# Prompt attention: value products scaled by transposed reciprocals in place of normalised weights

## The chip, the cores and the metric

One core of a Trainium2 chip runs one launch of the kernel. The metric is the time of an execution on the device in microseconds (us), smaller is better. Three runs of the kernel before gave 2717.93, 2722.41 and 2722.72 us.

## What is computed

The reference is one inference step of a two-layer decoder trunk for a prompt of 1024 tokens and eight samples of one token, all in float32. Layer 0 is a matrix-memory mixer with a pooling mixer, layer 1 a multi-head latent attention; each is followed by a squared-ReLU MLP. The change touches the prompt's attention in layer 1 alone (`mla_attend`, causal, 8 heads, the same for every block of 128 queries):

```python
s = (einsum(q_lat, keys_c) + einsum(q_pe, keys_pe)) * MLA_SCALE
s = where(k_pos <= q_pos, s, -inf)
pr = softmax(s, axis=-1)
o = einsum('bhts,bsr->bthr', pr, keys_c)      # then heads = o x w_uv per head
```

The kernel projects keys and values per head, so a head's output is softmax(s) x V, with V of 128 columns a head.

## The kernel before, in words

The program is written engine by engine: each engine has its own list of instructions, and semaphores order them. Stages follow one another, with `phase_end` (every engine drains and meets the others) between them. The prompt attention runs over four pairs of heads: `pair(0)` is written out, pairs 1 to 3 are a hardware loop. A pair begins with the projections of queries, keys and values; then come 16 steps m, eight query blocks t = m % 8 for each of two heads h. Step m works on the lower triangle only: 128 queries against (t+1) x 128 keys.

- TensorE: `scores(m)` writes the scores of a step into two PSUM banks (banks 0 and 1 for even m, 2 and 3 for odd), five float32 products for each 512 columns. It waits for the exponential of step m-2 (`att_e`). `transposes(m)` turns the weights, block by block, into banks 4 and 5 in groups of up to four blocks; a group waits until the group two before has been copied out (`att_pt`). `values(c)` multiplies the transposed weights of the two steps 2c and 2c+1 with V into the first 256 columns of bank 6 or 7. The order on TensorE is scores(0), then for each m: scores(m+1), transposes(m) and, at even m from 2 on, values(m/2 - 1); values(7) stands at the end.
- VectorE: `maxima(m)` adds the causal mask to the last block (line 1623) and takes the negated row maximum (line 1625). `normalise(m)` waits for the exponential, takes the reciprocal of the row sums (line 1632) and multiplies the weights by it in SBUF (line 1634). `output(c)` copies the 256 columns of a value product to the output tile `oT` (line 1640). The order is maxima(m), normalise(m) and, at odd m from 3 on, output((m-3)/2); output(7) at the end.
- ScalarE: `exps(m)` computes the exponential of scores minus maximum into `pr[m % 2]` and the row sums into `den` (line 1111; the trace shows the second part as the read of an accumulator). `copies(m)` moves the transposed groups from PSUM into `PT` (line 1119). The order is exps(0), exps(1), copies(0), exps(2), copies(1), exps(3) and so on: copies(m-1) stands behind exps(m).
- SP loads the weights of the next pair when the projections of a pair are through, and POOL gathers the first cache pages of the next stage at the end.

Line 2153 is the transposes, 2163 and 2165 the value product, 2140 to 2144 the scores. Line 2225, in the next stage (the samples), transposes two blocks in the same way. Tiles in the trace: `Z` holds weights, values and `PT`, `M` the small columns (`nmx`, `den`, `rden`) and further tiles, `cst` the identity and the mask, `G` the output.

Of the kernel before, what the change touches and what calls it, by code (L numbers as in the profile page):

```python
# [14 lines left out]
ds = bass.ds  # L15

P = 128
# [3 lines left out]
NS = 8  # L21
T = SEQ + NS
# [25 lines left out]
HA = 8  # L48
# [3 lines left out]
NPT = SEQ // P  # L52
# [76 lines left out]
def build(nc, a, o):  # L129
    with ExitStack() as ctx:  # L130
# [5 lines left out]
        def sem(name):  # L136
            if name not in sems:
                sems[name] = ctx.enter_context(nc.semaphore(name))
            return sems[name]
# [146 lines left out]
        qps = tm(HA // 2, 2, NS)  # L286
        nmx, den, rden = (tm(2) for _ in range(3))
        rsin = [M[:, 2 * T:3 * T], M[:, 4 * T:5 * T]]
# [6 lines left out]
        qsm = tm(2, NS)  # L295
        tm_at = 7 * T + 4 * P + 2 * HA * NS + HA // 2 * NS * 3 + 6 + 2 * NS * HA + 2 * NS
        ltok = [M[:, tm_at + T:tm_at + T + KVR + ROPE], W[:, SLOTS * D - KVR - ROPE:SLOTS * D]]
# [905 lines left out]
        def _(dve):  # L1203
# [377 lines left out]
            def pair(i):  # L1581
# [46 lines left out]
                def normalise(m):  # L1628
                    n = i * 16 + m
                    L = (m % NPT + 1) * P  # L1630
                    dve.wait_ge(sem("att_e"), n + 1)
                    dve.reciprocal(rden[:, m % 2:m % 2 + 1], den[:, m % 2:m % 2 + 1]).then_inc(sem("att_rd"), 1)
                    dve.wait_ge(sem("att_rd"), n + 1)
                    dve.tensor_scalar(pr[m % 2][:, 0:L], pr[m % 2][:, 0:L], rden[:, m % 2:m % 2 + 1], None, ALU.mult)\  # L1634
                       .then_inc(sem("att_p"), 1)

                def output(c):
                    dve.wait_ge(sem("att_pv"), i * NPT + (c + 1))
                    t = 2 * c % NPT
                    dve.tensor_copy(oT[:, ds(i * 2 + 2 * c // NPT, 1), t * P:(t + 2) * P], bank[6 + c % 2][:, 0:2 * P].unsqueeze(1))\  # L1640
                       .then_inc(sem("att_o"), 1)

# [141 lines left out]
        def _(pe):  # L1784
# [291 lines left out]
            def pair(i):  # L2076
# [70 lines left out]
                def transposes(m):  # L2147
                    pe.wait_ge(sem("att_p"), i * 16 + (m + 1))
                    for g, (first, count) in enumerate(GROUPS[m % NPT]):
# [7 lines left out]
                def values(c):  # L2157
# [4 lines left out]
                    for k in range(t + 1):  # L2162
                        pe.matmul(bank[6 + c % 2][:, 0:2 * P], v[:, k, :], PT[c % 2][:, k, :, :].rearrange("p a t -> p (a t)"),  # L2163
                                  start=(k == 0), stop=False)
                    pe.matmul(bank[6 + c % 2][:, P:2 * P], v[:, t + 1, :], PT[c % 2][:, t + 1, 1, :], start=False, stop=True)\
                        .then_inc(sem("att_pv"), 1)

# [178 lines left out]
```

## Time and profile before

| | |
|---|---|
| runs | 2717.93, 2722.41, 2722.72 us; median 2722.41 |
| profiled execution | 2724.61 us, of which the profile's span is 2722.8 us |
| mean granted TensorE clock | 0.985 of full speed |
| TensorE matmuls, busy | 2615.7 us, 96% of the span |
| VectorE busy | 1129.1 us, 41% |
| ScalarE busy | 591.9 us, 22% |
| GpSimd (POOL) busy | 803.2 us, 30% |

The profile is that of one execution. PE is TensorE's matmul row and PEld its weight loads, DVE is VectorE, ACT ScalarE; times are in us unless marked ns. The ends of matmuls are modelled and they overlap, so the spacing of two starts says what one costs in a stream, and not its listed duration. The granted clock is a share of 2.4 GHz. "<-" in a row names the instruction that released the wait.

### The profile page before, as it was taken

The numbers are of one execution on the slowest core, as the hardware profiler recorded it, in microseconds if no ns is written. First come the engines' busy times: TensorE is split into PE (matmuls) and PEld (weight loads), VectorE is DVE, ScalarE is ACT, GpSimd is POOL, SyncE is SP. The second block draws the span as 40 slices with busy tenths as digits, with TensorE's granted clock in tenths as the row PEclk, the third lists the DMA queues.
The fourth block names the chain that finished last, engine by engine and source line by source line (L and its number), as shares of the span: only waits on it lengthen the run. The fifth ranks groups of instructions, "written<-read, shape, count | busy, mean of one in ns | idle before, by whom it ended". The sixth has DMA issues, their size and how long they took to land.

```text
span 2722.8 us, 42429 instructions
## 1 busy us (share of the span) xinstructions
PE 2615.7 (96%) x16925; PEld 2440.4 (90%) x16925; DVE 1129.1 (41%) x2061; ACT 591.9 (22%) x1306; POOL 803.2 (30%) x432
## 2 busy tenths in 40 slices
PE   8999689999999999999998997998999999999998
PEld 8999656999999999999677776777999999999998
DVE  4446833422222222254535444556752222222224
ACT  3003521210111011131334333452221011101113
POOL 1005601433333333323000001334543333333330
PEclk9999899999999999999999999999999999999999
DMA  3124301211111111111100002882211111111101
GB/s 97 48 71 136 105 20 31 78 47 47 46 46 46 46 46 46 39 54 28 39 1 20 19 6 110 280 281 64 67 48 47 47 46 46 46 46 47 47 30 62
DMA packets 191165, 168.60 MB, mean 62 GB/s; under 512 B 16036, under 2 KB 180134, under 8 KB 186829
## 3 DMA queue, kind: packets, MB, share of 16 engines
q1 hardware_dynamic: 172926, 115.33, 14.5%
q0 software_dynamic: 7584, 41.98, 4.5%
q10 hardware_dynamic: 10551, 9.83, 1.1%
q8 instruction: 73, 1.20, 0.2%
q14 instruction: 31, 0.25, 0.0%
HBM read 157.97 MB, written 9.36 MB: 61 GB/s over the span
## 4 chain that ended last, share of the span: by engine, by line
PE 87%; DVE 8%; issue 2%; ACT 1%; PEld 1%; DMA 1%; ACTq 0%; PEldq 0%; SPq 0%; DVEq 0%
PE psum L1997 27%; PE psum L2013 26%; PE psum L509 9%; PE psum L1834 8%; PE psum L2037 3%; PE psum L2200 3%; PE psum L2163 2%; PE psum L2290 2%; PE psum L2212 1%; DVE M L1625 1%; PE psum L2235 1%; DVE Zr L432 1%; PE psum L2153 1%; DVE Z L1634 1%; PEld psum L1790 1%
## 5 line engine op out<-in xcount | busy, mean ns | idle before, releaser
L1512 DVE TENSOR_TENSOR X<-psum,X 128x344 f32<-128x344 f32 x384 | 197.7, 516 | 472.6 <-PE psum L2013 472.6
L1997 PE MATMUL psum<-Gr,Mr 128*128 128x344 f32 x1536 | 368.7, 322 | 8.9 <-DVE Zr L432 8.9
L2013 PE MATMUL psum<-Zr 128*128 128x344 f32 x2304 | 365.9, 320 | 1.2 <-DVE X L1512 1.2
L2013 PE MATMUL psum<-Zr,Mr 128*128 128x344 f32 x2304 | 365.7, 320 | 0.0
L1997 PE MATMUL psum<-Gr,Zr 128*128 128x344 f32 x1536 | 365.4, 320 | 0.0
L2013 PEld LDWEIGHTS psum<-Zr 128*128 128x128 f32 x2304 | 363.4, 188 | 1.5 <-DVE X L1512 1.5
L2013 PEld LDWEIGHTS psum<-Zr,Mr 128*128 128x128 f32 x2304 | 363.5, 188 | 0.0
L1040 ACT ACTIVATE Zr<-M 128x344 fp32r<-128x344 f32 x192 | 94.4, 492 | 1180.1 <-DVE M L1500 1180.1
L774 POOL TENSOR_TENSOR Mr<-W,ones 128x1024 fp32r<-128x1024 f32 x72 | 138.5, 1923 | 587.6 <-PE psum L1997 217.0
L774 POOL TENSOR_TENSOR Zr<-W,ones 128x1024 fp32r<-128x1024 f32 x75 | 144.4, 1925 | 517.6 <-PE psum L2013 232.8
L1997 PEld LDWEIGHTS psum<-Gr,Mr 128*128 128x128 f32 x1536 | 267.7, 189 | 9.8 <-DVE Zr L432 9.5
L1997 PEld LDWEIGHTS psum<-Gr,Zr 128*128 128x128 f32 x1536 | 266.0, 188 | 0.0
L1997 PE MATMUL psum<-Zr,Mr 128*128 128x344 f32 x768 | 246.6, 321 | 0.0
L1997 PE MATMUL psum<-Zr 128*128 128x344 f32 x768 | 245.7, 320 | 0.0
L1834 PE MATMUL psum<-Gr,Wr 128*128 128x344 f32 (+1 forms) x1008 | 241.2, 321 | 1.5 <-DVE Wr L1235 1.2
L1500 DVE SCALAR_TENSOR_TENSOR M<-psum,rstd 128x344 f32<-128x344 f32 x192 | 99.1, 516 | 323.3 <-PE psum L1997 323.1
L509 PE MATMUL psum<-Z,W 128*128 128x344 f32 x768 | 223.3, 453 | 2.3 <-DVE Mr L1591 1.7
L509 PEld LDWEIGHTS psum<-Z,W 128*128 128x128 f32 x768 | 145.5, 190 | 78.6 <-DVE Mr L1591 2.2
L1503 DVE TENSOR_TENSOR Zr<-M,Zr 128x344 fp32r<-128x344 f32 x192 | 124.5, 649 | 181.8 <-ACT M L1041 181.8
L776 POOL TENSOR_TENSOR Zr<-W,Zr 128x1024 fp32r<-128x1024 f32 x75 | 186.6, 2488 | 5.9
L776 POOL TENSOR_TENSOR Mr<-W,Mr 128x1024 fp32r<-128x1024 f32 x72 | 181.8, 2525 | 5.6
L1834 PEld LDWEIGHTS psum<-Gr,Wr 128*128 128x128 f32 (+1 forms) x1008 | 170.4, 183 | 5.9 <-DVE Wr L1235 1.8
(363 smaller groups left out, 3545.9 us busy)
## 6 DMA issues: line engine op xcount, KB each, us to landing
W<-in_w_up SPq DMA_DIRECT2D x64, 512.0 KB, 4.1
W<-in_w_down SPq DMA_DIRECT2D x64, 512.0 KB, 3.5
W<-in_w_in SPq DMA_DIRECT2D x26, 512.0 KB, 4.0
W<-in_w_out SPq DMA_DIRECT2D x20, 512.0 KB, 3.9
Z<-in_x_prompt SPq DMA_DIRECT2D x8, 512.0 KB, 6.8
M<-kq_scratch ACTq DMA_DIRECT2D x8, 512.0 KB, 4.5
out_y_p<-Z SPq DMA_DIRECT2D x8, 512.0 KB
M<-decay_scratch SPq DMA_DIRECT2D x6, 512.0 KB, 3.8
```

The costliest lines, as they stand in the source:

```text
L509: mm = pe.matmul(out, w, rhs(k), start=(k == 0), stop=(k == len(weights) - 1))
L774: pool.tensor_tensor(wh, raw, ones[:, 0:1].to_broadcast([P, D]), ALU.mult).then_inc(sem("mlp_hi"), 1)
L776: pool.tensor_tensor(wl, raw, wh.bitcast(F32), ALU.subtract).then_inc(sem("mlp_split"), 1)
L1040: act.activation(hh[layer][:, m, blk(b)], rt[v % 2], ACT.Square).then_inc(sem("mlp_hh"), 1)
L1500: dve.scalar_tensor_tensor(out=rt[v % 2], in0=bank[v % DBANKS][:, 0:TB], scalar=0.0, in1=rstd[:, blk(b)], op0=ALU.max, op1=ALU.mult).then_ ...
L1503: dve.tensor_tensor(hl[layer][:, m, blk(b)], rs[v % 2], hh[layer][:, m, blk(b)].bitcast(F32), ALU.subtract)\
L1512: dve.tensor_tensor(x[:, m, blk(b)], bank[v % DBANKS][:, 0:TB], x[:, m, blk(b)], ALU.add)\
L1834: mm = pe.matmul(bank[v % DBANKS][0:rows, 0:TB], w[:, k, 0:rows], r[:, k, blk(b)], start=(k == 0 and c == 0), stop=(k == KD - 1 and c == 2))
L1997: mm = pe.matmul(bank[v % DBANKS][:, 0:TB], w[:, k, :], r[:, k, blk(b)], start=(k == 0 and c == 0), stop=(k == KD - 1 and c == 2))
L2013: mm = pe.matmul(bank[v % DBANKS][:, 0:TB], w[:, k, :], r[:, k, blk(b)], start=(k == 0 and c == 0), stop=(k == KH - 1 and c == 2))
L2037: mm = pe.matmul(bank[v % DBANKS][:, 0:TB], w_[:, k, :], r[:, k, blk(b)], start=(k == 0 and c == 0), stop=(k == KD - 1 and c == 2))
L2200: mm = pe.transpose(bank[t % 4][:, k * P:(k + 1) * P], src, ident)
```

## The change

The weights are transposed as the exponential leaves them. `normalise(m)` keeps the reciprocal only, into one of four columns `rden` (two before), and `transposes(m)` waits for the exponential itself. Behind the two steps' value product TensorE waits for the second reciprocal and transposes both columns, each broadcast over 128 columns, into columns 256 to 511 of the same PSUM bank: the reciprocals then stand as rows over all partitions. `output(c)` copies the product to SBUF, waits for that copy, and multiplies it in place by the rows in PSUM.

```diff
--- before.py
+++ after.py
@@ -284,7 +284,8 @@
         qlat = tm(2, HA, NS)
         qpr = tm(HA // 2, NS)
         qps = tm(HA // 2, 2, NS)
-        nmx, den, rden = (tm(2) for _ in range(3))
+        nmx, den = (tm(2) for _ in range(2))
+        rden = tm(4)
         rsin = [M[:, 2 * T:3 * T], M[:, 4 * T:5 * T]]
         rtmp = M[:, 3 * T:4 * T]
         oT = gx
@@ -293,7 +294,7 @@
         wuv_pair = W[:, 4 * 2 * HQ + 4 * P:4 * 2 * HQ + 8 * P].rearrange("p (k n) -> p k n", k=2)
         olat = tm(2, NS * HA)
         qsm = tm(2, NS)
-        tm_at = 7 * T + 4 * P + 2 * HA * NS + HA // 2 * NS * 3 + 6 + 2 * NS * HA + 2 * NS
+        tm_at = 7 * T + 4 * P + 2 * HA * NS + HA // 2 * NS * 3 + 8 + 2 * NS * HA + 2 * NS
         ltok = [M[:, tm_at + T:tm_at + T + KVR + ROPE], W[:, SLOTS * D - KVR - ROPE:SLOTS * D]]
         assert tm_at + T + KVR + ROPE <= M_COLS and 4 * 2 * HQ + 8 * P + T <= SLOTS * D - KVR - ROPE
         qrope = [MR[:, tm_at:tm_at + T], WR[:, 4 * 2 * HQ + 8 * P:4 * 2 * HQ + 8 * P + T]]
@@ -1627,18 +1628,16 @@
 
                 def normalise(m):
                     n = i * 16 + m
-                    L = (m % NPT + 1) * P
                     dve.wait_ge(sem("att_e"), n + 1)
-                    dve.reciprocal(rden[:, m % 2:m % 2 + 1], den[:, m % 2:m % 2 + 1]).then_inc(sem("att_rd"), 1)
-                    dve.wait_ge(sem("att_rd"), n + 1)
-                    dve.tensor_scalar(pr[m % 2][:, 0:L], pr[m % 2][:, 0:L], rden[:, m % 2:m % 2 + 1], None, ALU.mult)\
-                       .then_inc(sem("att_p"), 1)
+                    dve.reciprocal(rden[:, m % 4:m % 4 + 1], den[:, m % 2:m % 2 + 1]).then_inc(sem("att_rd"), 1)
 
                 def output(c):
                     dve.wait_ge(sem("att_pv"), i * NPT + (c + 1))
                     t = 2 * c % NPT
-                    dve.tensor_copy(oT[:, ds(i * 2 + 2 * c // NPT, 1), t * P:(t + 2) * P], bank[6 + c % 2][:, 0:2 * P].unsqueeze(1))\
-                       .then_inc(sem("att_o"), 1)
+                    out = oT[:, ds(i * 2 + 2 * c // NPT, 1), t * P:(t + 2) * P]
+                    dve.tensor_copy(out, bank[6 + c % 2][:, 0:2 * P].unsqueeze(1)).then_inc(sem("att_p"), 1)
+                    dve.wait_ge(sem("att_p"), i * NPT + (c + 1))
+                    dve.tensor_tensor(out, bank[6 + c % 2][:, 2 * P:4 * P].unsqueeze(1), out, ALU.mult).then_inc(sem("att_o"), 1)
 
                 for m in range(16):
                     maxima(m)
@@ -2145,7 +2144,7 @@
                     mm.then_inc(sem("att_s"), 1)
 
                 def transposes(m):
-                    pe.wait_ge(sem("att_p"), i * 16 + (m + 1))
+                    pe.wait_ge(sem("att_e"), i * 16 + (m + 1))
                     for g, (first, count) in enumerate(GROUPS[m % NPT]):
                         gi = GBASE[m] + g
                         wait(pe, "att_pt", i * GPAIR + (gi - 1))
@@ -2162,8 +2161,12 @@
                     for k in range(t + 1):
                         pe.matmul(bank[6 + c % 2][:, 0:2 * P], v[:, k, :], PT[c % 2][:, k, :, :].rearrange("p a t -> p (a t)"),
                                   start=(k == 0), stop=False)
-                    pe.matmul(bank[6 + c % 2][:, P:2 * P], v[:, t + 1, :], PT[c % 2][:, t + 1, 1, :], start=False, stop=True)\
-                        .then_inc(sem("att_pv"), 1)
+                    pe.matmul(bank[6 + c % 2][:, P:2 * P], v[:, t + 1, :], PT[c % 2][:, t + 1, 1, :], start=False, stop=True)
+                    pe.wait_ge(sem("att_rd"), i * 16 + (2 * c + 2))
+                    for j in range(2):
+                        mm = pe.transpose(bank[6 + c % 2][:, (2 + j) * P:(3 + j) * P],
+                                          rden[:, (2 * c + j) % 4:(2 * c + j) % 4 + 1].to_broadcast([P, P]), ident)
+                    mm.then_inc(sem("att_pv"), 1)
 
                 scores(0)
                 for m in range(16):
```

## Rows read from the trace of the kernel before

**Rows 1.** From the page: the chain that ended last, by engine.

```profile
PE 87%; DVE 8%; issue 2%; ACT 1%; PEld 1%; DMA 1%; ACTq 0%; PEldq 0%; SPq 0%; DVEq 0%
```

**Rows 2.** Windows, one attention stretch each: start:end, length, busy (count), PEclk, DMA.

```profile
1350.15:1406.44 56.29, 49.58 (x273) 42.10 (x274) 29.49 (x71) 22.75 (x57) 0.00 (x0) 0.97 0.09 24
1444.72:1501.16 56.44, 49.57 (x272) 41.81 (x273) 29.48 (x71) 22.38 (x56) 0.00 (x0) 0.97 0.09 24
1539.61:1595.78 56.17, 48.20 (x272) 40.72 (x273) 29.49 (x71) 22.39 (x56) 0.00 (x0) 1.00 0.09 23
1634.22:1691.58 57.36, 50.46 (x272) 42.68 (x272) 29.80 (x71) 22.39 (x56) 5.01 (x6) 0.94 0.20 80
```

**Rows 3.** Groups 1340 to 1700: busy, mean ns, idle before, releaser.

```profile
L2153 PE MATMUL psum<-cst,Z 128*128 128x128 f32 x288 | 45.6, 286 | 25.1 <-DVE Z L1634 25.1
...
L1634 DVE TENSOR_SCALAR Z<-Z,M 128x128 f32<-128x128 f32 (+3 forms) x64 | 33.5, 523 | 2.2
```

**Rows 4.** Timeline, step 8 of the third pair: start, length, engine, line, operation.

```profile
1565.12 1.06 ACT L1119 COPY Z<-psum 128x512 f32<-128x512 f32 x2
...
1566.24 3.29 PE L2163 MATMUL psum<-Z 128*128 128x256 f32 x14
```

**Rows 5.** Timeline, steps 0 to 2 of the third pair.

```profile
1541.72 0.16 DVE L1632 RECIPROCAL M<-M 128x1 f32<-128x1 f32 x1 [0.68 <-ACT Z L1111]
1541.92 0.29 DVE L1634 TENSOR_SCALAR Z<-Z,M 128x128 f32<-128x128 f32 x1
1542.12 0.29 DVE L1623 TENSOR_TENSOR psum<-psum,cst 128x128 f32<-128x128 f32 x1
...
1543.51 0.16 DVE L1632 RECIPROCAL M<-M 128x1 f32<-128x1 f32 x1 [0.63 <-ACT Z L1111]
...
1543.97 0.29 DVE L1623 TENSOR_TENSOR psum<-psum,cst 128x128 f32<-128x128 f32 x1
...
1545.37 0.19 ACT L1111 ACTIVATION_READ_ACCUMULATOR Z<-psum,M 128x1 f32 x1
...
1546.35 0.54 PE L2153 MATMUL psum<-cst,Z 128*128 128x128 f32 x3 [0.64 <-DVE Z L1634]
```

**Rows 6.** Timeline, step 4 of the third pair.

```profile
1551.13 0.20 ACT L1111 ACTIVATION_READ_ACCUMULATOR Z<-psum,M 128x1 f32 x1
...
1551.23 0.58 ACT L1119 COPY Z<-psum 128x512 f32<-128x512 f32 x1
...
1552.24 0.76 PE L2153 MATMUL psum<-cst,Z 128*128 128x128 f32 x5 [0.82 <-DVE Z L1634]
```

**Rows 7.** Timeline, steps 14 and 15 of the third pair.

```profile
1585.77 0.85 ACT L1119 COPY Z<-psum 128x512 f32<-128x512 f32 x2
...
1586.92 0.98 PE L2153 MATMUL psum<-cst,Z 128*128 128x128 f32 x7 [0.68 <-DVE Z L1634]
...
1589.90 0.38 PE L2165 MATMUL psum<-Z 128*128 128x128 f32 x2
...
1590.62 1.09 PE L2153 MATMUL psum<-cst,Z 128*128 128x128 f32 x8 [0.34 <-DVE Z L1634]
```

**Rows 8.** Timeline, the output copy and mask of step 8, third pair.

```profile
1563.71 0.42 DVE L1640 COPY G<-psum 128x256 f32 x1
...
1564.11 0.30 DVE L1623 TENSOR_TENSOR psum<-psum,cst 128x128 f32<-128x128 f32 x1
```

**Rows 9.** Timeline of TensorE in the sample stage, two transposes.

```profile
1746.48 0.38 PE L2225 MATMUL psum<-cst,M 128*128 128x128 f32 x2
1746.69 1.04 PE L2200 MATMUL psum<-cst,Z 128*128 128x128 f32 x8
```

**Rows 10.** From the page: a sum of PSUM and SBUF on VectorE.

```profile
L1512 DVE TENSOR_TENSOR X<-psum,X 128x344 f32<-128x344 f32 x384 | 197.7, 516 | 472.6 <-PE psum L2013 472.6
```

**Rows 11.** Line 1640: ns minimum/median/maximum, first and last start.

```profile
L1640 DVEq FUSED_REGOPS  x24: 57/57/81, 1454.1 to 1691.8; - x24
```

**Rows 12.** Window in the fourth attention stretch, columns as in rows 2.

```profile
1636.10:1642.80 6.70, 5.86 (x18) 4.68 (x19) 4.03 (x12) 1.98 (x9) 0.00 (x0) 0.51 0.42 174
```

## The prediction, before the change was run

> **What bounds the kernel now.** I read the page's chain first: it lies on TensorE for 87% of the span [rows 1], so an edit of VectorE's work pays only where TensorE stands still for it. The diff touches one stage, the prompt attention, which runs four times, once for each pair of heads. The windows of the four stretches (first score matmul to the next projection, or to the end of the last product) come next: 56.29, 56.44, 56.17 and 57.36 us, 226.3 in all, 8% of the span [rows 2]. The clock column is 1.00 in the third, 0.97 and 0.94 elsewhere, so I take the third as the clean pattern. Third, the groups of that stage: TensorE sat idle for 25.1 us before the transposes of line 2153, all of it put down to the normalising multiply of line 1634, 64 of them, 33.5 us of VectorE's time [rows 3]. So the removed work is on the path, and these 25.1 us, with a little that the weight copies hold up, are the most that the change can give. Last, I walked the timeline of the clean pair.
>
> Call a step m (0 to 15: two heads of eight query blocks; m%8+1 key blocks wide). On TensorE the order is scores(m+1), transposes(m) and, at even m from 2 on, the value product of two steps. The even transposes wait: mask, maximum, exponential, reciprocal, multiply, transposes is a chain of latencies. Most odd ones come behind values and scores and find their weights ready.
>
> **What is removed.** The multiply, and the reciprocal as a link of the chain: transposes(m) will follow the last part of the exponential, the read of its accumulator. For the signal from ScalarE to TensorE I allow 0.06 us, as from the end of the copies (1565.12 + 1.06) to the value product (1566.24) [rows 4].
>
> Steps 0 to 2. VectorE runs in order, so the next mask now follows the reciprocal. Mask(1) started at 1542.12; the reciprocal ends at 1541.72 + 0.16 = 1541.88, 0.24 earlier. Mask(2) started at 1543.97, where the reciprocal ends at 1543.67: another 0.30. So exp(2) ends at 1545.02 and not at 1545.56, and transposes(2) start at 1545.08, not at 1546.35: 1.27 us won [rows 5].
>
> Step 4. The accumulator read ends at 1551.33: transposes at 1551.39 and not at 1552.24, 0.85. The fifth transpose needs the PSUM bank that the copy of step 3 frees (1551.23 + 0.58, and 0.06): 1551.87, where four transposes at 0.11 would be through at 1551.83. I keep 0.81 [rows 6]. Step 12 has the same shape.
>
> Step 14. Here a wait takes the place of the removed one. ScalarE runs copies(m-1) behind exp(m), and the first four transposes need the first copy of step 13. It starts at 1585.77 and takes 0.58 as in [rows 6], so they start at 1586.41 and not at 1586.92: 0.51, less than the chain alone would give [rows 7]. Step 6 has the same shape.
>
> Step 8. Here I expect a loss. Its value product waits for the second copy of step 7, which is queued behind exp(8), which waits for mask(8). Before, mask(8) at 1564.11 came right behind the copy of the output at 1563.71 [rows 8]. Now the product comes two transposes later (0.25, counted below), and the output is copy, wait, multiply: 0.53 longer (below). 0.53 lost.
>
> Step 10 has step 2's width. The chain alone gives 1546.35 - 1545.62 = 0.73 [rows 5]; I take off 0.12 for the longer output ahead of its mask, an estimate from the step's own slack: 0.61.
>
> Step 15. Its transposes at 1590.62 could issue right behind the value product, whose last two matmuls start at 1589.90 and take 0.22: 0.50 won before the new transposes are counted [rows 7].
>
> The other steps give nothing. Sum for a pair: 1.27 + 0.81 + 0.51 - 0.53 + 0.61 + 0.81 + 0.51 + 0.50 = 4.49 us.
>
> **What is added on TensorE.** Eight times a pair, behind a value product: a wait on reciprocals that were done a step before (at the last product, in the same step, under 2 us of work), and two transposes of 128 columns. The nearest rows are two transposes behind met waits in the sample stage: they start at 1746.48 and the next block at 1746.69, 0.21 [rows 9]. I take 0.25. No row shows a weight load that reads one column 128 times. The low end is 0.21, and not less, since two loads and two streams are issued in any case. The high end is 0.5: the 0.38 that the row lists from first start to last end, and 0.12 to start again. I stay near the low end, since the row has the same instruction, tile and type. All of it lies on TensorE's path: 8 x 0.25 = 2.0 us a pair.
>
> A single transpose of the stage lists 286 ns [rows 3], but overlaps with the next: eight take 1.09 [rows 7]. The Trainium skill (TensorE: Matmul & The Clock Gate, Part 4: PE-mode transpose) puts one at about 275 ns in a kernel's context. That agrees with the listed mean here and not with the spacing. Were it the price in the stream, two would be 0.55, a pair 4.49 - 4.4, and the change worth nothing.
>
> **What is added on VectorE.** A product of 256 PSUM columns with SBUF, in place, 32 times. Such an operation on 344 columns takes 516 ns [rows 10] and the copy of 256 takes 0.42 [rows 8], so 0.42 to 0.52; I take 0.43, near the row of the same width. With the wait for its own copy (0.04, as from the reciprocal's end at 1541.88 to the multiply at 1541.92, [rows 5]) and one more address register step (57 ns, [rows 11]) it is 0.53. That lies beside TensorE's work except at steps 8 and 10, counted above, and at the very end, where the next stage waits until all engines have drained, so 0.53 once. VectorE's load falls from 33.5 us [rows 3] to 32 x 0.43 = 13.8, which pays nothing by itself.
>
> Edits with one answer: rden's two more columns move later tiles by 8 bytes (no row prices that; nothing, or some ns either way). SP's weight loads for the next pair start at the end of the projections and don't move; POOL's gathers wait for the last scores and come a little earlier. The upper half of banks 6 and 7, where the new rows go, had no other use in the stage.
>
> **Clock.** In the fourth stretch TensorE idled for step 0's chain, and from 1636.1 to 1642.8 the granted clock was 0.51, the 1.2 GHz level [rows 12]. That stretch is 1.2 us longer than the third; the first two are 0.1 and 0.3 longer [rows 2]. If shorter idle times keep the clock up, these 1.6 us come back. If it falls as before and the removed idle time no longer hides it, then by the mean clock (0.03, 0.03 and 0.06 short of 56 us each) up to 1.7, 1.7 and 3.4 us of work are late, 5.2 more than today. I take zero, between -1.6 and +5.2.
>
> **Sum.** 4.49 - 2.0 = 2.49 a pair, 10.0 in four, less 0.5 at the end: 9.5 us. The profiled execution took 2724.6 (span 2722.8), so 2715.1. The median of the runs is 2722.4, 2.2 below it: 2712.9, say 2713.
>
> **Rivals.**
> A. The forecast: 2713; with the unknowns 2710 to 2718. Chance 0.64.
> B. Two transposes in the stream cost about 0.5, because the wait or the one-column load breaks the pipelining: 4 x (4.49 - 4.0) - 0.5 = 1.5 us gained, 2721. For it: no row has a broadcast weight load. Against: [rows 9]. Chance 0.21.
> C. Slower. Place: behind the last value matmul of each product. The wait lets the stream run empty, and each transpose is alone in the array: three times the 0.286 of a single one [rows 3] is 0.86. It decides from (4.49 - 0.13) / 8 = 0.55 on. Price: 32 x 0.86 - 4 x 4.49 + 0.5 = 10.1 us longer, 2732.5. Against it: the transposes of [rows 9] stand behind waits too. Chance 0.08.
> D. The clock falls in every pair for as long as in the fourth (6.7 us) and nothing hides it: 3.35 each, 13.4 less the 1.6 paid today, so 11.8 - 9.5 = 2.3 us longer, 2724.7. For it: the stage keeps little slack. Against: ahead of that point there will be less idle time, not more. Chance 0.07. The Trainium skill (same page, same part) says that transposes don't engage the full clock, which would favour D; here the third stretch ran at 1.00 with 72 transposes among its 272 matmuls [rows 2].
> That the multiply wasn't on the path is excluded by the releaser in [rows 3].
>
> **How the numbers follow.** A is the likeliest: 2713. A change of under 0.2% (5.4 us, about what a measurement can tell here) ends above 2717; of A's 0.64 some 0.02 lie there. Faster: 0.62. Same: B, D and that rest, 0.30. Slower: C, 0.08. The range goes from 2707 (transposes at 0.21, the clock kept up, 2 us of scatter) to 2722, which takes in B and leaves out C and most of D.
>
> **What would show it.** Right: four stretches near 53.7; the idle time before the transposes down to some 10 us and put down to the exponential and the copies; the two new transposes 0.21 to 0.28 from first start to the next block; mask(8) behind the output. Wrong: a gap at the new wait (B, C), a clock column below 0.94 (D), or stretches still at 56.

## The result, and the profile after

The changed kernel takes 2705.77 us (median of four runs, 2703.68 to 2708.81), the kernel before beside it 2720.17 (four runs, 2717.30 to 2722.72). The ratio is 0.9942, 95% interval 0.9927 to 0.9957: faster by 0.6%, 14.4 us between the medians. The forecast was 2713, between 2707 and 2722. The direction was right; the gain was forecast as 9.5 us and is about half as much again, and the time lies below the range. Of all the runs that stood beside the experiments, 94 of the kernel before have a mean of 2721.0, and 10 of the changed kernel 2706.3.

The profiled run of the changed kernel took 2708.81 us, its span is 2707.0. First the windows of its four attention stretches, as in [rows 2]: start:end, length, busy time of TensorE, its weight loads, VectorE, ScalarE and GpSimd (count), granted TensorE clock, DMA share, GB/s. Here and in all windows below, the fourth reaches to the first matmul of the next stage; by that measure the fourth of the kernel before is 58.19, not 57.36.

```profile
1350.54:1404.26 53.72, 50.78 (x288) 43.82 (x289) 24.71 (x62) 22.64 (x57) 0.00 (x0) 0.97 0.09 25
1442.71:1496.71 54.00, 51.01 (x288) 43.97 (x289) 24.87 (x62) 22.31 (x56) 0.00 (x0) 0.97 0.10 25
1535.16:1589.08 53.92, 50.91 (x289) 43.85 (x290) 24.88 (x62) 22.31 (x56) 0.00 (x0) 0.97 0.09 24
1627.51:1682.79 55.28, 51.06 (x289) 43.73 (x289) 25.85 (x65) 22.32 (x56) 4.76 (x6) 0.97 0.21 83
```

About 2.5 us less in each, with 16 more matmuls. The groups of the stage, 1340 to 1700 us, say where it came from. Columns as in [rows 3]; line 2152 is the transposes of the weights (2153 before), 2167 the new transposes of the reciprocals, 1640 the new multiply.

```profile
L2152 PE MATMUL psum<-cst,Z 128*128 128x128 f32 x288 | 45.1, 284 | 8.3 <-ACT Z L1112 4.5 <-ACT Z L1120 3.0
...
L1640 DVE TENSOR_TENSOR G<-psum,G 128x256 f32 (+1 forms) x32 | 13.6, 424 | 1.1
...
L2167 PE MATMUL psum<-cst,M 128*128 128x128 f32 x64 | 12.2, 273 | 0.0
...
L2167 PEld LDWEIGHTS psum<-cst,M 128*128 128x128 f32 x64 | 8.0, 138 | 0.0
```

The 25.1 us that TensorE stood idle before the transposes [rows 3] are 8.3, and what ends them is no longer VectorE but the exponential (line 1112) and the copies (line 1120): near the 10 us and the two releasers that were forecast. Before the new transposes there is no idle time at all, so the wait on the reciprocals holds nothing up, and rivals B and C are out. A weight load that reads one column 128 times lists 138 ns, the ordinary one of line 2152 143.

What the new transposes cost in the stream is seen in a stretch of TensorE's timeline (start, length, what, count; the last row is the next block of scores):

```profile
1542.02 0.38 PE L2164 MATMUL psum<-Z 128*128 128x128 f32 x2
1542.24 0.38 PE L2167 MATMUL psum<-cst,M 128*128 128x128 f32 x2
1542.38 0.48 PE L2139 MATMUL psum<-Zr 128*128 128x512 f32 x1
```

In the kernel before, the scores started 0.14 behind the row of the last value matmuls (1547.30 after 1547.16 in the third pair). Now they start 0.14 behind the row of the new transposes, and that one 0.22 behind the row of the value matmuls: 0.22 more, near the low end (0.21) of the bounds.

### The profile page after: what moved, and what is told of

Its sections match the earlier page's. It is cut to its first block, busy times and chain, and to the rows that moved or that the text cites. A ratio compares the mean times of both kernels' runs of the same rounds, so it can differ in the third digit from the quotient of the medians.

```text
span 2707.0 us, 42525 instructions
## 1 busy us (share of the span) xinstructions
PE 2617.9 (97%) x16989; PEld 2444.9 (90%) x16989; DVE 1112.2 (41%) x2029; ACT 591.3 (22%) x1306; POOL 805.0 (30%) x432
## 4 chain that ended last, share of the span: by engine, by line
PE 87%; DVE 6%; issue 3%; ACT 1%; PEld 1%; DMA 1%; POOLq 0%; POOL 0%; ACTq 0%; PEldq 0%; SPq 0%; DVEq 0%
PE psum L1996 27%; PE psum L2012 26%; PE psum L510 9%; PE psum L1833 8%; PE psum L2036 3%; PE psum L2203 3%; PE psum L2293 2%; PE psum L2162 2%; PE psum L2215 1%; PE psum L2238 1%; DVE Zr L433 1%; PE psum L2152 1%; DVE M L441 1%; PEld psum L1789 1%; DVE M L1740 1%
```

## The experiments

### Both kernels again

No edit. Names of theories in this round: "race" is a race at the head of the next stage, between SyncE's two small copies and GpSimd's first gathers, which the change might turn; "scatter" is that nothing outside the attention stage depends on the version.

> The kernel before, unchanged, profiled a second time. Behind the attention stage the sample stage waited 6.6 us from its start to ScalarE's first copy of the rotary queries (1692.44 to 1699.05), while the changed kernel waited 3.0 us (1682.82 to 1685.81). Theory Race: POOL's first page gather of the stage started 0.38 us behind SP's first small copy in the kernel before and 0.68 us behind it in the changed one, so the second small copy was overtaken by the gather's traffic in the kernel before; as the start of POOL hangs on which engine drains last, this repeats: again about 6.6 us. Theory Scatter: the 3.6 us differ from run to run in both kernels; then this profile may show 3 as well as 6.6. The clock in the output projection (0.69 and 0.59 in two stretches behind 1893.8, about 3 us) may differ in either theory. Time: ratio 1.000 within 0.2%.

> The changed kernel, unchanged, profiled a second time. Race: the wait from the stage's start to ScalarE's first copy is again about 3.0 us. Scatter: it may be 6.6. In both, the four attention stretches are again near 53.8 us and the ratio to the kernel before 0.994 to 0.995 (13 to 16 us less).

The kernel before came out at 2722.47 us, ratio 1.0003 (0.999 to 1.0017), the changed kernel at 2707.00, ratio 0.995 (0.9935 to 0.9965). The windows of the kernel before, again:

```profile
1346.15:1402.59 56.44, 50.52 (x273) 42.88 (x273) 29.61 (x71) 22.72 (x57) 0.00 (x0) 0.94 0.09 24
1441.04:1497.95 56.91, 49.58 (x272) 41.88 (x273) 29.61 (x71) 22.35 (x56) 0.00 (x0) 0.97 0.09 24
1536.40:1593.64 57.24, 50.51 (x273) 42.81 (x273) 29.70 (x71) 22.35 (x56) 0.00 (x0) 0.94 0.08 23
1632.11:1690.88 58.77, 50.65 (x272) 42.72 (x272) 30.23 (x73) 22.36 (x56) 4.96 (x5) 0.94 0.20 78
```

And the third of the changed kernel, with rows of its timeline: the transposes of steps 2, 4 and 6, then step 8 on three engines, then the transposes of steps 14 and 15.

```profile
1528.16:1581.42 53.26, 49.84 (x289) 42.48 (x289) 24.86 (x62) 22.35 (x56) 0.00 (x0) 1.00 0.09 25
```

```profile
1533.59 0.55 PE L2152 MATMUL psum<-cst,Z 128*128 128x128 f32 x3 [0.20 <-ACT Z L1112]
...
1538.92 0.76 PE L2152 MATMUL psum<-cst,Z 128*128 128x128 f32 x5
...
1546.59 0.98 PE L2152 MATMUL psum<-cst,Z 128*128 128x128 f32 x7
...
1550.78 0.42 DVE L1640 TENSOR_TENSOR G<-psum,G 128x256 f32 x1
1551.12 0.29 DVE L1624 TENSOR_TENSOR psum<-psum,cst 128x128 f32<-128x128 f32 x1
...
1552.13 1.06 ACT L1120 COPY Z<-psum 128x512 f32<-128x512 f32 x2
...
1553.24 3.29 PE L2162 MATMUL psum<-Z 128*128 128x256 f32 x14 [0.16 <-ACT Z L1120]
...
1572.67 0.98 PE L2152 MATMUL psum<-cst,Z 128*128 128x128 f32 x7
...
1576.09 1.04 PE L2152 MATMUL psum<-cst,Z 128*128 128x128 f32 x8
```

Two stretches at a granted clock of 1.00 can now be laid side by side: the third of the first profile before (56.17) and this one (53.26), 2.91 us a pair where 2.49 was forecast. The account by steps stands further down. The clock column tells the second thing: in this profile of the kernel before no stretch kept 1.00, in this one of the changed kernel two did (the second, 53.36, too). From the first score to the next stage the kernel before takes 342.3 and 344.7 us in two profiles, and 343.8 in that of the next experiment, the changed kernel 332.3 and 330.8, and 330.2 in a later profile: 343.6 and 331.1 in the mean, 12.5 us (10.0 in the first pair of profiles). So most of the gain lies in the stage that the diff touches, and it is more than the steps' 9.5.

### GpSimd held back, in the kernel before

In the first profile before, ScalarE waited 6.6 us at the head of the sample stage for two small copies, in the first profile after 3.0. Does the change turn that?

```diff
 phase_end(pool, 4)
+pool.wait_ge(sem("sample_in"), 32)
 for n in range(4, NS * NQ):
```

> The kernel before, with one wait more on POOL: its page gathers of the sample stage (the fifth page on) start when SP's two small copies of the rotary queries have landed. The attention stage is that of the kernel before. Race: ScalarE's first copy comes about 3.0 us behind the stage's start and not 6.6, and the kernel takes 3 to 4 us less than the kernel before (ratio 0.9985), unless the later gathers hold up the pages. Scatter: no change of the median beyond 0.1%.

2718.30 us (2715.58 to 2723.37), ratio 0.9991 (0.998 to 1.0001): not told from no change. The wait is 3.0 us in its profile, but it is 3.0 also in the second profile of the kernel before, without that edit. So the long wait is something that this kernel has in some runs and not in others, and this experiment left open how many. The spread of the runs, 13 us in the kernel before, is 8 here.

### Without what the change adds

```diff
-pe.wait_ge(sem("att_rd"), i * 16 + (2 * c + 2))
-for j in range(2):
-    mm = pe.transpose(...)
 ...
-dve.tensor_tensor(out, bank[6 + c % 2][:, 2 * P:4 * P].unsqueeze(1), out, ALU.mult)
```

> The changed kernel without the added half: no transposes of the reciprocals and no multiply on the output, so the attention's output is left unnormalised (its values are wrong by the row sums; all other work is as in the changed kernel). Prices the additions. By the prediction's terms the two transposes cost 0.22 to 0.25 eight times a pair (1.8 to 2.0 us) and the longer output 0.5 at step 8 and 0.1 at step 10, so each attention stretch should be 2.3 to 2.6 us shorter than the changed kernel's 53.8, about 51.4, and the kernel 9.5 to 11 us faster than the changed one (about 2695; ratio to the kernel before 0.9905). Rival, that the additions hide beside the copies' waits: under 5 us faster.

The attention's output stays unnormalised here. 2700.76 us, ratio 0.9926 (0.9911 to 0.9941), not the 2695 that was expected. Its second stretch (the third is as long):

```profile
1440.92:1492.09 51.17, 48.13 (x272) 40.75 (x273) 22.11 (x55) 22.39 (x56) 0.00 (x0) 1.00 0.10 27
```

Beside 56.17, taking away the multiply and the link is worth 5.00 us a pair; beside 53.26, the two transposes and the output's multiply cost 2.09. The forecast had 5.14 for the one (4.49 and the 0.53 and 0.12 that the longer output costs in steps 8 and 10) and 2.65 for the other. So it was the added side that had been set too dear. The stage as a whole takes 323.7 us, 7.4 less than the changed kernel's, and not 8.4 (four times 2.09): its fourth stretch, 54.20, no longer ends with TensorE's or VectorE's work but with GpSimd's drain. The time is only some 6 us under the changed kernel's. What hides the rest of the 7.4 was not traced; the output projection behind the samples, which this edit leaves alone, takes 101.7 us in some profiles and 104.8 in others, and took 104.8 in this one. In the changed kernel that end is already reached, as the chain of its first profile shows (start, length, what), with TensorE's and VectorE's last rows of the stage and TensorE's first of the next:

```profile
1672.55 10.19 POOLq L391
```

```profile
1681.19 0.38 PE L2167 MATMUL psum<-cst,M 128*128 128x128 f32 x2
...
1682.17 0.42 DVE L1640 TENSOR_TENSOR G<-psum,G 128x256 f32 x1
...
1682.79 0.44 PE L2203 MATMUL psum<-cst,Z 128*128 128x128 f32 x2 [1.22 <-POOLq L391]
```

VectorE ends at 1682.59, GpSimd's queue at 1682.74: a near tie.

### The new transposes twice

```diff
-for j in range(2):
+for j in (0, 1, 0, 1):
     mm = pe.transpose(bank[6 + c % 2][:, (2 + j) * P:(3 + j) * P], ...)
```

> The changed kernel with each pair of reciprocal transposes issued twice (the second pair writes the same values over the first). Theory 'spacing': two transposes cost TensorE what they are apart in the changed kernel's timeline, 0.22 us; 32 more pairs of them make 7.0 us, and the four stretches of the stage, 331.6 us together from the first score to the sample stage, become about 338.6; the kernel ends near 2713. Theory 'listed latency': each costs the 0.27 us that the group of them lists as mean duration, 64 more make 17 us, 2723. A result under 2709 would say that they hide in idle time of TensorE.

The profile answers the first theory: the clean stretch and the four transposes are

```profile
1538.94:1593.94 55.00, 51.60 (x304) 44.27 (x305) 24.84 (x62) 22.32 (x56) 0.00 (x0) 1.00 0.09 24
```

```profile
1545.40 0.60 PE L2167 MATMUL psum<-cst,M 128*128 128x128 f32 x4
1545.75 0.48 PE L2139 MATMUL psum<-Zr 128*128 128x512 f32 x1
```

0.35 from the first to the next block where two take 0.14: 0.21 for two more. The pair is 1.74 us longer (55.00 for 53.26), 0.22 for each of eight, and the stage takes 338.4 us, as said. So two reciprocal transposes cost 0.22 in the stream. The Trainium skill (TensorE: Matmul & The Clock Gate, Part 4: PE-mode transpose) gives about 275 ns for one in a kernel's context, in a passage on bf16. That is again the listed mean (273 ns, here of float32), and two and a half times what one adds here.

The time was not as said: 2716.46 us, ratio 0.9982 (0.997 to 0.9994), instead of 2713, with runs from 2708.66 to 2722.87. The profiled run, the slowest of them, has the long wait at the head of the sample stage, 6.9 us.

### Copies ahead of the exponential, in both kernels

```diff
 exps(0)
 for m in range(16):
+    copies(m)
     if m + 1 < 16:
-        if m > 0:
-            copies(m - 1)
         exps(m + 1)
-    else:
-        copies(m - 1)
-copies(15)
```

> The changed kernel with one edit on ScalarE: the weight copies of a step are issued ahead of the exponential of the next step instead of behind it. Theory 'queue': what is late next after the change is the copy that stands behind an exponential on ScalarE (the transposes of steps 6 and 14 and the value product of step 8 wait for it: 0.3, 0.3 and 1.1 us a pair by the changed kernel's timeline). With the copies ahead those waits go: 1.0 to 1.5 us a pair, 4 to 6 us, 2701 to 2703. Theory 'chain': the exponential of the next step now waits for transposes and copies that it does not need; every even step starts 0.3 us later, about 1 us a pair, and the kernel is 3 to 5 us longer, 2710.

> The kernel before with ScalarE's copies of a step ahead of the next step's exponential, the edit that made the changed kernel about 1 us a pair shorter. Theory 'new wait': the copies became the last to come only when the multiply had left the chain; in the kernel before the exponential would now wait for transposes that themselves wait for the multiply, so the stage gets longer by 0.5 to 1 us a pair, 2722 to 2725. Theory 'old wait': the copies behind the exponential were in the way before as well, and the same 1 us a pair is won, 2716 to 2717.

On the changed kernel 2702.72 us (2700.35 to 2703.98), ratio 0.9934 (0.9921 to 0.9948), and 326.7 us from the first score to the next stage where it had 331.1. A clean stretch of it and the group of its transposes (line 2148 there):

```profile
1529.77:1581.97 52.20, 49.27 (x288) 42.57 (x289) 24.83 (x62) 23.64 (x56) 0.00 (x0) 1.00 0.09 25
```

```profile
L2148 PE MATMUL psum<-cst,Z 128*128 128x128 f32 x288 | 44.0, 280 | 7.4 <-ACT Z L1112 7.2
```

1.06 us less a pair, and the timelines place it: 0.33 at the transposes of step 6, 0.35 more at the value product of step 8, 0.32 at the transposes of step 14. Of the copies at most 0.2 us is left among the releasers. On the kernel before the same edit does harm: 2724.58 us, ratio 1.0016 (1.0003 to 1.0029), and two of its stretches at full clock are

```profile
1441.23:1498.79 57.56, 48.43 (x272) 40.78 (x273) 29.36 (x71) 23.09 (x56) 0.00 (x0) 1.00 0.08 24
1537.25:1594.59 57.34, 48.28 (x273) 40.76 (x274) 29.36 (x71) 23.10 (x56) 0.00 (x0) 1.00 0.08 23
```

1.4 and 1.2 over 56.17. So the copy behind the exponential is the wait that took the place of the multiply at steps 6, 8 and 14, as the prediction had named it; what was the better order on ScalarE before the change is the worse one after it.

### TensorE's idle time filled, in both kernels

```diff
+def fill(count, into):
+    for _ in range(count):
+        pe.transpose(bank[into][:, 3 * P:4 * P], ident, ident)
+fill(8, 5)                            # ahead of the waits of scores(0)
 ...
+    fill({0: 8, 1: 4, 2: 4}.get(m, 0), 7)   # changed kernel: {0: 5}
     transposes(m)
```

> The kernel before with idle time of TensorE filled: 8 transposes of the identity into an unused bank ahead of the stage's first scores, and 8, 4 and 4 ahead of the transposes of steps 0, 1 and 2, where TensorE waits for ScalarE and VectorE anyway. Nothing that is computed changes. Theory 'clock': the granted clock falls to 0.50 for some microseconds at the head of most stretches because TensorE stood idle just before, and this costs the kernel before about 2.8 us (sum of the four stretches over four times the clean one); filled, the four stretches keep a granted clock of 1.00, take about 56.2 us each, and the kernel ends 2 to 3 us earlier, 2717. Theory 'hidden': the fall of the clock falls into idle time and costs nothing, or the fillers delay the chain: no gain, 2720 to 2722, whatever the clock column says.

> The changed kernel with the same filling where it still idles: 8 transposes of the identity ahead of the first scores and 5 ahead of the transposes of step 0. Theory 'clock': its stretches lie 1.6 us in all over four clean ones; filled they take about 53.3 us each at a granted clock of 1.00, and the kernel ends 1 to 2 us earlier, 2705. Beside the filled kernel before, the difference of the two is then the steps' alone, 4 x 2.9 - 0.5 = 11 us. Theory 'hidden': no change, 2706 to 2707, and the difference of the two filled kernels stays at 13 to 14 us.

The kernel before, filled, 2717.60 us, ratio 0.9986 (0.9974 to 0.9998); the changed one 2704.82, ratio 0.9945 (0.993 to 0.996). The windows, before first:

```profile
1346.77:1403.24 56.47, 51.14 (x289) 44.22 (x289) 29.48 (x71) 22.88 (x57) 0.00 (x0) 0.97 0.09 24
1441.79:1497.94 56.15, 49.94 (x292) 42.53 (x291) 29.49 (x71) 22.38 (x56) 0.00 (x0) 1.00 0.09 24
1536.49:1592.66 56.17, 50.02 (x292) 42.55 (x291) 29.51 (x71) 22.39 (x56) 0.00 (x0) 1.00 0.08 23
1631.21:1688.37 57.16, 50.16 (x291) 42.51 (x289) 30.01 (x72) 22.39 (x56) 4.97 (x5) 1.00 0.20 78
```

```profile
1344.81:1398.88 54.07, 51.40 (x293) 44.62 (x294) 24.62 (x62) 22.67 (x57) 0.00 (x0) 0.97 0.09 25
1437.43:1490.68 53.25, 50.38 (x296) 42.97 (x295) 24.83 (x62) 22.34 (x56) 0.00 (x0) 1.00 0.09 25
1529.24:1582.47 53.23, 50.40 (x296) 42.96 (x295) 24.82 (x62) 22.34 (x56) 0.00 (x0) 1.00 0.09 25
1621.03:1675.60 54.57, 50.54 (x296) 42.88 (x293) 25.70 (x65) 22.34 (x56) 4.75 (x5) 1.00 0.21 83
```

With TensorE kept at work at the head of a stretch the clock stays at 1.00 in the last three (the first stays at 0.97), and the lengths are the clean ones, 56.15 and 53.25. The fillers ahead of the first scores are not quite free: between two stretches lie 38.55 us where it was 38.45, in both kernels. This prices the clock. From the first score to the next stage the filled kernel before takes 341.6 us, 2.0 under the mean of the three unfilled profiles; the changed one 330.8, 0.3 under its mean. So the falling clock costs the kernel before some 2 us in this stage and the changed kernel hardly any, and 1.7 of the 12.5 us are the clock's, in the mean of three profiles each: by profile it is 0.7, 3.1 and 2.2 before, 1.5, 0.0 and -0.6 after. The filled kernels differ by 10.8 us there: that is the steps' share. The times agree less closely: the filled kernel before came down to the 2717 of 'clock', but 2704.82 can't be told from the changed kernel without filling, and the two filled medians lie 12.8 us apart (by the ratios 11), between the 11 of 'clock' and the 13 to 14 of 'hidden'. The Trainium skill (same page and part) says that transposes don't engage the full clock. These rows speak against it: the filling is nothing but transposes, and stretches that stood at 0.94 and 0.97 without it stand at 1.00 with it. (The trace lists a transpose as a MATMUL; whether it runs in the page's transpose mode isn't seen there.)

### The start of the next stage

In ten of the profiles so far GpSimd was free to start its gathers. The rows of three kernels show the head of the sample stage: SyncE's first small copy, GpSimd's first gather with what released it, and ScalarE's first work, which waits for the copies. The kernel before:

```profile
1692.44 0.73 SPq L664 DMA_DIRECT2D M<-M  x1
1692.82 0.94 POOL L821 DMA_INDIRECT Z<-in_cache_latent,idx  x1 [5.72 <-DVEq L390]
...
1699.05 0.22 ACT L1145 COPY Z<-M 128x16 f32<-128x16 f32 x1 [10.87 <-DMA M<-M]
```

The changed kernel:

```profile
1682.82 0.73 SPq L665 DMA_DIRECT2D M<-M  x1
1683.50 0.94 POOL L822 DMA_INDIRECT Z<-in_cache_latent,idx  x1 [6.03 <-POOLq L391]
...
1685.81 0.22 ACT L1146 COPY Z<-M 128x16 f32<-128x16 f32 x1 [8.02 <-DMA M<-M]
```

Where VectorE's drain (DVEq) opens the stage, the gather is 0.38 us behind the copy and ScalarE starts 6.6 us after it; where GpSimd's own drain (POOLq) does, 0.68 and 3.0. The long case is in the first profile before and in that of the doubled transposes; the short one in the other three of the kernel before and its edits, and in all five of the changed kernel's side. The long wait is 3.6 us longer. Two runs with GpSimd held back, on the doubled and on the changed kernel:

> The kernel with the reciprocal transposes issued twice, and GpSimd made to wait for the two small copies of the sample stage before its first gather of that stage. In the profile of the doubled kernel ScalarE waited 6.9 us for those copies, as in the first profile of the kernel before (6.6); in all other profiles 3.0. Each time that it was long, the stage was opened by VectorE's drain and GpSimd's first gather began 0.25 to 0.38 us behind SyncE's first copy; each time that it was short, by GpSimd's own drain and 0.68 us behind. Theory 'race': the long wait costs 3.6 us in the part of the runs in which VectorE drains last; with the gathers held back it is 3.0 always, and the doubled kernel comes down from 2716.5 to 2713, the changed kernel plus 7.0, with a spread well under the 14 us it had. Theory 'scatter': the wait has no part in the spread; 2716 to 2717.

> The changed kernel with the same wait of GpSimd. Theory 'race': in the changed kernel VectorE ends early enough for GpSimd's drain to come last, the copies win already, and nothing changes: 2706 to 2707 (then the change has gained the lost races of the kernel before as well, some 2 us on the median). Theory 'scatter': nothing changes either. 2703 or less would say that the changed kernel still loses the race in a part of its runs.

The doubled kernel: 2715.77 us, ratio 0.9986 (0.9974 to 0.9998). The median did not come down to 2713; its spread went from 14 us to 7, and the wait is 3.0 in the profile. But some 28 us into the sample stage VectorE has a wait there for a store, as long only in one other profile with held gathers (in those with free gathers it is 3.1 at most, in most of them none):

```profile
1713.91 0.15 DVE L1689 COPY M<-M 128x1 f32<-128x1 f32 x1 [5.12 <-DMA sample_scratch<-M]
```

The pages of that stage, from its first matmul to the output projection, take 167.6 us in this profile, 169.9 in that of the doubled kernel with free gathers and 165.1 in those of the changed kernel, so only part of the lost race came back. Why the store is late is not known. The changed kernel with held gathers: 2706.73 (2704.49 to 2716.74), ratio 0.9953 (0.9938 to 0.9967), unchanged. So far the race is seen in profiles, not in medians. Next it was brought about on purpose, with a reduction at the very end of the stage that makes VectorE the last to drain:

```diff
+dve.tensor_reduce(nmx[:, 0:1], psum[:, 0:512], AX.X, ALU.max, negate=True)
 phase_end(dve, 4)
```

> The changed kernel with one more reduction over 512 PSUM columns on VectorE at the very end of the stage (its result is not used): VectorE then drains some 0.6 us later, behind GpSimd. Theory 'race': the next stage starts about 0.4 us later, opened by VectorE, GpSimd's gather gets off 0.25 to 0.4 us behind SyncE's first copy instead of 0.68, and ScalarE's wait for the two copies becomes 6.6 to 6.9 us: 4 us longer in all, 2710 to 2711. Theory 'scatter': 0.4 us longer, 2706 to 2707, the wait 3.0 as before.

> The same, with GpSimd made to wait for the two copies. Theory 'race': the wait is 3.0 us again, 2707. Theory 'scatter': as without that wait, whatever that is.

> The kernel before with the same reduction at the end of the stage: VectorE ends last in every run. Theory 'race': where the kernel before loses the race in about half of its runs, all of them lose it now: the lower half of its 2714 to 2728 goes away and the median rises by 0.4 and about 2 us, 2723. Were it lost nearly always by itself, 0.4 us; nearly never, 4 us. Theory 'scatter': 0.4 us, 2720 to 2722.

The changed kernel with it, 2711.85 us (2708.17 to 2713.97), ratio 0.9966 (0.9953 to 0.9979):

```profile
1679.12 0.73 SPq L665 DMA_DIRECT2D M<-M  x1
1679.30 0.94 POOL L822 DMA_INDIRECT Z<-in_cache_latent,idx  x1 [6.03 <-DVEq L391]
...
1685.48 0.22 ACT L1146 COPY Z<-M 128x16 f32<-128x16 f32 x1 [11.89 <-DMA M<-M]
```

The wait is 6.4 us again, in the kernel that never showed it, and the time is about 5 us longer than the changed kernel's, where the race said 4 and the scatter 0.4. In the profiles the pages take 168.3 us for 165.1. That who drains last decides the wait is shown. With GpSimd held back as well the wait is 3.0, but the time only 2710.12 (five runs, ratio 0.9958, 0.9944 to 0.9971) instead of 2707: the median gave back 1.7 us of it, and the intervals overlap, so that the cost of the lost race in the end lies somewhere between that and 5 us; by the profiles' pages it is 3.2. In the kernel before the reduction gave 2723.93, ratio 1.0006 (0.9997 to 1.0015), 2.1 us over the median beside it, and its fastest run is 2719.97 where the kernel before has 2716.78: what was said for a race that it loses in half of its runs (2723), but the interval also takes in 0.4 us. How often the kernel before loses it stays open.

### The parts together

The changed kernel with the copies first, the filling and GpSimd's wait.

> The changed kernel with the copies first, the filled idle time and GpSimd's wait together. If the parts add up: 1.05 us a pair from the copies (4.2), 0.8 from the clock in the stage and some 1.5 from the clock at the head of the sample stage, nothing from GpSimd's wait: 6 us under the changed kernel, 2700 to 2701. If the filling and the copies first win the same idle time, 2702 to 2703.

2700.97 us (2697.08 to 2704.30), ratio 0.9926 (0.9908 to 0.9944), as the sum of the parts had it. All four stretches stand at 1.00, and the stage takes 325.7 us, 17.9 less than in the kernel before. Not every part did as the sum had it: the profile has the same wait for a store as above (5.11 us), and the pages take 167.6 us, not the 163.4 that they take in the filled kernels with free gathers. It beats both kernels: 20 us under the one, 5 to 6 under the other.

## Why the direction was right, and where the sum fell short

The mechanism held point by point. The removed multiply was the last link before the transposes, and its 25.1 us of idle time became 8.3. What failed are sizes in the sum: the work added in the stage was set too dear (9.5 us gained by the steps, measured 10.8), the clock was taken at zero (1.7 in the mean), and 2 us were allowed for scatter where the runs of one kernel lie 14 us apart. The steps, from the two clean stretches (third pair before, starting 1539.61; third pair of the second profile after, starting 1528.16), each start taken from its pair's first score:

| step | before | after | gained so far | the step's own | predicted |
|---|---|---|---|---|---|
| transposes 2 | 6.74 | 5.43 | 1.31 | 1.31 | 1.27 |
| transposes 4 | 12.63 | 10.76 | 1.87 | 0.78 | 0.81 |
| transposes 6 | 20.59 | 18.43 | 2.16 | 0.51 | 0.51 |
| value product in 8 | 26.63 | 25.08 | 1.55 | -0.39 | -0.53 |
| transposes 10 | 33.44 | 31.47 | 1.97 | 0.64 | 0.61 |
| transposes 12 | 39.35 | 36.79 | 2.56 | 0.81 | 0.81 |
| transposes 14 | 47.31 | 44.51 | 2.80 | 0.46 | 0.51 |
| transposes 15 | 51.01 | 47.93 | 3.08 | 0.50 | 0.50 |
| end of the pair | 56.17 | 53.26 | 2.91 | 0.05 | |

(The step's own is the growth of the gain since the row above, with the 0.22 of the reciprocal transposes between them added back. The starts before are in [rows 4 to 7], those after above, except for step 6 before and steps 10 and 12 in both, which are from the same timelines.)

- The waits that come next were named rightly. Step 8 is a loss, because mask(8) at 1551.12 now stands behind copy and multiply of the output, and steps 6 and 14 stop at the copies. The two runs with the copies first show it: this order costs the changed kernel 1.06 us a pair and serves the kernel before.
- Added on TensorE: 0.22 for two transposes, not 0.25; 0.24 us a pair. The row at the low end [rows 9] was the right one to go by, and the prediction should have taken it as it stood.
- Step 8: 0.39 lost, not 0.53; 0.14 a pair. The multiply takes the 0.42 to 0.43 us that were said, but follows its copy with no visible address step, so the output is 0.4 longer, not 0.53. The end of the stage grew likewise less: 0.33 (54.57 less 53.24 for the filled changed kernel, 57.16 less 56.16 for the filled one before), where GpSimd's drain ends in a near tie.
- These sizes, with small ones of the other steps, make 2.91 a pair for 2.49, and 11.3 us (4 x 2.91 - 0.33) for 9.5; the filled stages differ by 10.8.
- The term that failed by most for its size was the clock. It was taken as zero, between -1.6 and +5.2. The kernel before pays 2.0 us for it in the mean of three profiles, the changed kernel 0.3: 1.7 us gained, with a scatter as large as itself. The one profile that the prediction had was on the good side of the kernel before (0.97, 0.97, 1.00, 0.94; the next one has 0.94, 0.97, 0.94, 0.94). Rival D had the sign wrong. That it is the shorter idle time at the head of a stretch which keeps the clock up in the changed kernel is argued from the filled kernels, not shown by itself.
- Not foreseen: the step "the next stage waits until all engines have drained" was read only for its length (0.53). It also decides who starts the next stage, and through that a wait of 3.0 or 6.6 us. The changed kernel has been on the short side in all its profiles, the kernel before not always. That the race exists is shown; its part in the gain is an estimate: by the profiles at most 3.6 us, and about 1.8 if the kernel before loses it half the time.
- The base and the range: 2722.4 was the median of three runs, and 94 runs have a mean of 2721.0. The 2 us of scatter in the range were too little for a kernel whose runs lie between 2714 and 2728. By its own terms (transposes at 0.21, 1.6 for the clock, 2 of scatter) the low end would even be 2708, not 2707. All these misses pointed the same way, and so the time came out just below the range.

Steps 10.8 and clock 1.7 make 12.5 us, which lies within both intervals of the ratio (11.7 to 19.9 us from the first round, 9.5 to 17.7 from the second). The medians differ by 14.4, the means of all runs by 14.7. Taken from the mean of 2721.0 they alone would give 2708.5, inside the range; where the last 2 us come from stays open. The race could give them, but other parts differ by as much between profiles of one kernel. The first two profiles are 15.8 us apart: 10.0 in the attention stage, 3.8 in the pages of the samples (the long wait), 3.1 in the output projection behind them, and -1.1 elsewhere. The windows of the output projection, before and after:

```profile
1861.27:1966.09 104.82, 101.65 (x617) 100.99 (x618) 69.67 (x71) 20.55 (x31) 53.34 (x24) 0.94 0.28 71
1847.87:1949.56 101.69, 98.57 (x618) 97.92 (x619) 70.52 (x71) 20.56 (x31) 56.02 (x24) 0.97 0.28 73
```

The same code at a lower granted clock is 3.1 us longer. The second profile of the changed kernel has 104.8 us there as well, and the kernel before with held gathers 101.7, so this goes with the run; whether the change shifts how often it happens, no run shows. Ahead of the attention stage, where the kernels are the same, the profiles lie between 1344.3 and 1351.0 us.

## What to carry over

When a link leaves a chain that several engines share, list for each step which wait is second, and then look whether the queue order that suited the old chain still suits the new one: here the same reorder of copies and exponentials makes a pair 1.2 to 1.4 us longer before the change and 1.1 us shorter after it. Take the price of an operation in a stream from the spacing of rows in the trace, not from its listed duration, and put no margin on a row with the same instruction, tile and type. One profile is one draw: where the clock column moves between like stretches, or two engines end a stage in a near tie, the gain in the time can differ from the gain in the steps by microseconds.

## What the runs showed of the hardware that was not expected

- Weights read from one column 128 times (stride 0) cost TensorE no more than ordinary ones: loads of 138 and 143 ns, transposes of 273 and 284 ns listed, two of them 0.22 us in the stream.
- The granted clock fell to its lower level, 0.5, for 3 to 7 us at the head of some stretches and not of others that look the same: TensorE stood idle 1.32 us ahead of the first transposes in the fourth stretch before, where it fell (0.51 in [rows 12]), and in the third, which ran at 1.00. Transposes of no use, put into such idle time, kept the last three stretches at 1.00 and didn't lengthen them (56.15 and 56.17 us with them, 56.17 without, at the same clock); ahead of the first scores they added 0.10 us a pair.
- 0.3 to 0.5 us in the order of two engines' first DMAs move a wait by 3.6 us: with the first gather 0.18 to 0.38 us behind the first small copy the copies were awaited 6.4 to 6.9 us, with 0.68 or more 3.0.
